# One decoder step: the logits' scaling moved from ScalarE to VectorE, and two weight splits issued later

## What was changed

In the attention step, z (scale and bias applied to the logits in PSUM) is written by a VectorE instruction, `scaled`, where a ScalarE Identity activation wrote it; |z| stays on ScalarE. `scaled` stands after `exponent` in a head's first step, and at the end of a step for the next one. At the start of the projection, `high` of unit D0+2 moves from the residual loop to after it, `low` of D0+2 likewise, and `low` of D0+3 moves from inside `norm(2)` to the general loop at n = 2.

```diff
@@ ScalarE, residual loop
                 square(KD + o, o % 2, Y[:, o, :])
-                if o == UT + 2:
-                    high(D0 + 2, 0, 0, folded=True)
+            high(D0 + 2, 0, 0, folded=True)
             root(2)
@@ ScalarE, exp_logits
-                bias = BIAS[:, k * GRP + g:k * GRP + g + 1]
-                nc.scalar.activation(T[:, 1, q], Z[:, 0, s % 2, q], ACT.Abs, scale=SCALE, bias=bias).then_inc(z_abs, 1)
-                nc.scalar.activation(T[:, 0, q], Z[:, 0, s % 2, q], ACT.Identity, scale=SCALE, bias=bias).then_inc(z_out, 1)
+                nc.scalar.activation(T[:, 1, q], Z[:, 0, s % 2, q], ACT.Abs, scale=SCALE,
+                                     bias=BIAS[:, k * GRP + g:k * GRP + g + 1]).then_inc(z_abs, 1)
@@ VectorE, norm
-            def norm(k, between=None):
+            def norm(k):
...
                 steps.done(V.reciprocal(RS[:], y))
-                if between is not None:
-                    between()
                 steps.done(V.tensor_tensor(t, RS[:], RS[:], ALU.mult))
@@ VectorE, residual loop
                     x1_rest(o - 1)
-                if o == UT + 4:
-                    low(D0 + 2, 0)
             x1_rest(KD - 1)
-            norm(2, lambda: low(D0 + 3, 1))
+            low(D0 + 2, 0)
+            norm(2)
@@ VectorE, attention
+            def scaled(k, g, s):
+                n = k * 16 + 4 * g + s
+                q = slice(FIRST_Q[s], SEQ)
+                dve.wait_ge(z_abs, n + 1)
+                if n:
+                    dve.wait_ge(l_ready, n)
+                V.tensor_scalar(T[:, 0, q], Z[:, 0, s % 2, q], SCALE, BIAS[:, k * GRP + g:k * GRP + g + 1],
+                                ALU.mult, ALU.add).then_inc(z_out, 1)
@@ VectorE, step
                     exponent(*before)
+                if s == 0:
+                    scaled(k, g, 0)
                 if next_unit is not None:
                     low(D0 + next_unit, next_unit % 2)
...
                 sp_rest(k, g, s)
+                if s < 3:
+                    scaled(k, g, s + 1)
@@ VectorE, loop over units
-                next_unit = n + 1 if 3 <= n < D_UNITS - 1 else None
+                next_unit = n + 1 if 2 <= n < D_UNITS - 1 else None
```

## The computation

```python
for layer in range(2):
    u = rms_norm(x, g_pre[layer])
    out = rglru_mixer(u, ...) if layer == 0 else stick_breaking_mixer(u, k_all, v_all, ...)
    x = x + rms_norm(out, g_post[layer])            # after layer 0: x1
    if layer == 0:
        s = rms_norm(x, kv_norm)
        k_new, v_new = s @ w_k, s @ w_v

# stick_breaking_mixer: q, gate = split(u @ w_in), then for each of 4 x 4 heads
z = q @ k.T / sqrt(128) + bias
log_keep = where(mask, log_sigmoid(-z), 0)          # -(max(z, 0) + log(1 + exp(-|z|)))
suffix = reverse_cumsum(log_keep) - log_keep
attn = where(mask, exp(log_sigmoid(z) + suffix), 0)
o = attn @ v
out = (o * silu(gate)) @ w_out
```

## Where the time went without the edit

| | before |
|---|---|
| median of 3 runs | 1835.39 us (1832.14 to 1836.79) |
| profiled execution, own time | 1835.39 us |
| span of the profile | 1833.6 us |
| TensorE (PE) busy | 1745.2 us, 95% |
| VectorE (DVE) busy | 1080.3 us, 59% |
| ScalarE (ACT) busy | 842.1 us, 46% |
| GpSimd (POOL) busy | 229.6 us, 13% |
| mean granted TensorE clock | 0.984 of full speed |

### Its profile

How to read it: one execution, slowest core, us unless ns; L and a number is a source line. 1 busy time by engine, 2 the same in 40 slices (tenths; PEclk the granted TensorE clock), 3 DMA queues, 4 the chain that set the end, 5 groups by cost and what they waited for, 6 DMA issues and landing times.

```text
span 1833.6 us, 35588 instructions
## 1 busy us (share of the span) xinstructions
PE 1745.2 (95%) x14063; PEld 1675.1 (91%) x14063; DVE 1080.3 (59%) x1853; ACT 842.1 (46%) x1310; POOL 229.6 (13%) x173
## 2 busy tenths in 40 slices
PE   6999999999999999996999999999998999999997
PEld 5999999999999999995898999989987888899996
DVE  4766555676567522228667576675766666642366
ACT  4444443344445322223366665666664555622343
POOL 1000000000000010101231322322311111001111
PEclk9999999999999999998999999999989999999997
DMA  7322323332232323236332222222213777622465
GB/s 239 116 75 87 90 81 92 92 92 75 85 92 63 87 84 88 86 86 192 103 93 58 71 70 60 80 58 64 76 50 115 210 232 218 192 80 82 134 184 188
DMA packets 293525, 197.97 MB, mean 108 GB/s; under 512 B 8379, under 2 KB 267579, under 8 KB 293307
## 3 DMA queue, kind: packets, MB, share of 16 engines
q1 hardware_dynamic: 290632, 187.36, 35.2%
q0 software_dynamic: 2720, 8.78, 1.3%
q10 hardware_dynamic: 68, 0.41, 0.1%
HBM read 180.55 MB, written 15.97 MB: 107 GB/s over the span
## 4 chain that ended last, share of the span: by engine, by line
PE 83%; DVE 8%; issue 4%; ACT 4%; DMA 1%; SPq 0%; ACTq 0%; POOL 0%; DVEq 0%
PE PS L720 23%; PE PS L722 23%; PE PS L721 23%; PE Z L983 2%; PE Z L720 2%; PE Z L722 1%; PE Z L721 1%; PE Z L993 1%; DVE WS L1659 1%; DMA xin<-in_x_prompt_dram 1%; PE Z L1017 1%; PE Z L1176 1%; DVE T L1949 1%; DVE T L1950 1%; DVE Y L1917 1%
## 5 line engine op out<-in xcount | busy, mean ns | idle before, releaser
L720 PE MATMUL PS<-U,WS 128*128 128x272 f32 x3680 | 1078.3, 293 | 26.4 <-DVE U L1924 15.1
L722 PE MATMUL PS<-U,WS 128*128 128x272 f32 x3680 | 1067.9, 290 | 0.0
L721 PE MATMUL PS<-U,WS 128*128 128x272 f32 x3680 | 1065.2, 289 | 0.0
L720 PEld LDWEIGHTS PS<-U,WS 128*128 128x128 f32 x3680 | 697.0, 189 | 39.9 <-issue 24.3
L721 PEld LDWEIGHTS PS<-U,WS 128*128 128x128 f32 x3680 | 697.3, 189 | 0.9
L722 PEld LDWEIGHTS PS<-U,WS 128*128 128x128 f32 x3680 | 696.5, 189 | 0.0
L1659 DVE TENSOR_TENSOR WS<-raw,WS 128x1024 fp32r<-128x1024 f32 (+1 forms) x223 | 274.5, 1231 | 379.0 <-ACT WS L1208 376.4
L1208 ACT ACTIVATE WS<-raw 128x1024 fp32r<-128x1024 f32 (+1 forms) x225 | 230.8, 1026 | 487.9 <-PE PS L722 486.1
L633 POOL TENSOR_TENSOR raw<-raw,GN 128x1024 f32<-128x1024 f32 x80 | 156.4, 1955 | 576.6 <-DMA raw<-in_b_w_in_dram 487.6
L642 POOL COPY T<-T 128x544 f32<-128x544 f32 x2 | 1.7, 861 | 611.9 <-ACT T L1347 562.4
L645 POOL TENSOR_TENSOR T<-T 128x544 f32<-128x544 f32 x24 | 34.2, 1426 | 280.4 <-ACT T L1347 280.4
(11 more groups left out here) (286 smaller groups left out, 2073.3 us busy)
## 6 DMA issues: line engine op xcount, KB each, us to landing
raw<-in_a_w_in_dram SPq DMA_DIRECT2D x80, 512.0 KB, 3.8
raw<-in_b_w_in_dram SPq DMA_DIRECT2D x64, 512.0 KB, 4.1
raw<-in_a_w_out_dram SPq DMA_DIRECT2D x32, 512.0 KB, 3.9
KPG<-in_cache_k_dram SPq DMA_DIRECT2D x64, 256.0 KB, 3.0
raw<-in_b_w_out_dram SPq DMA_DIRECT2D x32, 512.0 KB, 4.0
VPG<-in_cache_v_dram SPq DMA_DIRECT2D x60, 256.0 KB, 3.0
RAW<-in_b_w_out_dram SPq DMA_DIRECT2D x12, 512.0 KB, 5.1
scratch_x<-T POOLq DMA_DIRECT2D x16, 272.0 KB, 3.1
```

What stands on the lines that cost most here:

```text
L720: pe.matmul(psum, w_hi, x_hi, start=first, stop=False)
L721: pe.matmul(psum, w_hi, x_lo, start=False, stop=False)
L722: return pe.matmul(psum, w_lo, x_hi, start=False, stop=last)
```

## Measured

Change in run time: +0.75%.

| | before | after |
|---|---|---|
| median of 7 runs | 1832.14 us (1827.96 to 1836.79) | 1846.09 us (1842.26 to 1851.51) |
| ratio, 95% interval | | 1.0075 (1.0053 to 1.0096) |
| span of the profile | 1833.6 us | 1841.7 us |
| VectorE busy | 1080.3 us | 1137.3 us |
| ScalarE busy | 842.1 us | 822.4 us |

The change makes the kernel 0.75% slower, 14 us. The medians of before differ a little from table to table, because every comparison has its own runs of it on the same chip.

A forecast was written before the change was run, and what follows sets the result against it. TensorE, busy 95% of the span, was taken as the bound, so time moves only by its waits. Attention -4.2 and projection start +2.0 gave about -2 us: 1833 us, range 1826 to 1842.

The forecast's parts named there:

- The attention: Attention stage: without the 0.68 us ScalarE read the exp begins 0.38 us earlier; eleven TensorE waits, a gain of 4.2 us.
- the unit that the forecast took as its pattern: Attention unit with two steps: exponent ended at 969.02, exp began at 969.40; VectorE's 0.71 us idle fits the new read.
- The strongest way to the other side: Attention: a quarter of VectorE's some 35 us more work reaches TensorE, giving 1846 us; chance of slower 0.20.
- The added work: VectorE in the attention: some 35 us more work, from new reads of 0.6 to 0.7 us.
- The wait named beside it: At each head's first step, the new read makes the next unit's weight remainder wait for ScalarE; no separate size given.
- The start of the projection: Start of the projection: 1.1 us gained in the residual loop, D0+3's remainder 3.5 us later; about 2 us lost, gain included.
- a 1.1 us gain in the residual loop: Start of the projection: the residual loop loses the 1.13 us remainder of unit D0+2, a gain of 1.1 us.
- a start of D0+3 that comes 3.5 us later: Start of the projection: D0+3's remainder follows the whole norm, strip 0 and key's split, ending at 894.0 instead of 890.45.
- 1.5 us absorbed by a wait that was there anyway: Start of the projection: TensorE already waited up to 1.5 us at the next such unit, so about 2 us should stay.
- The total: Whole kernel: -4.2 + 2.0, about -2 us, so 1833 us, within the spread; chance of same 0.55.

## Review

### Why the prediction was wrong

The main cause of the measured loss (1846.09 against 1832.14 us) is the order on VectorE at each head's first step. The new read of the logits waits there for ScalarE, and the weight remainder (`low`) of the next unit stands behind it. That remainder comes late, so it frees its buffer late, and the gain multiplication on GpSimd that follows the buffer's next load then falls on the remainder after it, which takes up to 2.79 instead of 1.22 us. With the attention part of the change alone the kernel was 0.45% slower (1839.14 against 1830.50 us); with the remainder issued ahead of the read, and nothing else altered, 0.05% (-0.06 to 0.15%). The second cause, 0.26% alone, is the late remainder of D0+3, the fourth weight unit of the second layer's input projection.

1. The attention was forecast as a gain of 4.2 us, eleven waits of TensorE times 0.38 us, because the exp could start without waiting for ScalarE's read of the logits. This step failed: the attention part alone lost 8.6 us. The mechanism exists, at a smaller size. In the trace before, the 0.38 to 0.39 us between the end of the exponent and the exp stands ahead of seven of the eleven waits, all in units with two steps, and after the change it is 0.03 us in these seven units: in the unit that the forecast took as its pattern, the exponent ends at 977.43 us and the exp starts at 977.46. With the gain multiplications cut to one element, the attention part removed seven waits of some 0.34 us, 2.9 us with a smaller rest, and the kernel was 1.8 us faster at the median (1809.34 against 1811.16 us, where the ranges of five runs each just touch). The 4.1 us by which the wait for the split of the attention weights fell in the profile after is no proof of the gain: with z left on ScalarE and only the start changed, that wait was 12.1 us as well, against 16.7 before and 12.6 after.

2. The step took one two-step unit as the pattern for all, looked at VectorE's idle time there (0.71 us, and the new read fitted it), and put the delay of VectorE's other instructions at nothing. There is a loop: a remainder frees its buffer, the next load is issued, some 4 us later GpSimd's multiplication begins and takes 1.92 us, and a remainder that begins within these is stretched. At the fourth head before, the multiplication ended at 1010.63 us and the next remainder began at 1010.82: there was 0.19 us to spare. The change brought the first remainder 1.46 us later behind its exponent, and the next one came 4.65 instead of 6.20 us after its end, in the middle of the multiplication. Of the 16 remainders that follow a head's first one, 14 were stretched instead of 2; in all, 29 remainders instead of 11, by 30.8 instead of 6.9 us, and VectorE's exponents and splits behind them came late: TensorE's wait for the exponent rose from 3.8 to 9.8 us.

3. The strongest way to the other side was put as a quarter of VectorE's 35 us of added work reaching TensorE, with 1846 us, and the remainder's wait for ScalarE at each head's first step was named beside it. The added work was sized right, 37.3 us (the read was taken as 384 to 512 columns; half of the 64 have 256). That the time came out at 1846 us is luck, as the quarter had no part in it: with the same 37.3 us of added work and the other order, the kernel took 1831.46 against 1830.50 us. The wait named beside it was the start of the chain, though its meeting with GpSimd was not foreseen.

4. The start of the projection was forecast as a loss of 2 us: a 1.1 us gain in the residual loop, a start of D0+3 that comes 3.5 us later, 1.5 us absorbed by a wait that was there anyway. These terms were right: 1.1 us gained, TensorE's gap ahead of D0+3 4.9 us longer (3.5 us later after a 1.1 us earlier start makes 4.6), 1.7 us absorbed. The term left out is the clock, as the forecast let the time move by TensorE's waits alone: behind the 5.2 us wait, the granted clock was 0.53 from 893.4 to 900.0 us, which cost 2.7 us in this trace, and 1.3 us in that of the start alone. The start alone made the kernel 0.26% slower (0.15 to 0.37%), 4.4 us at the medians; with D0+3's remainder back inside the norm no loss was left (ratio 0.9990, 0.9977 to 1.0003), and the clock was 1.00 from 880 to 900 us. What the wait and what the slow clock behind it cost was not tried apart.

5. The total was forecast as 2 us less, within the spread, and came out 14 us more. Of these 16 us, the attention makes some 12.8 (a loss of 8.6 for a gain of 4.2) and the start 2.4.

How the loss divides among single collisions was not tried. The trace after is 8 us longer than that before, where the medians differ by 14 us, so the size varies from run to run.

### What to carry to other kernels

Before an instruction is put on an engine that feeds a loop of buffers, see what stands behind it in program order, and whether it waits for another engine: here a 0.48 us read that waited for ScalarE, put ahead of the weight remainder, cost 0.45%, and the same read put behind it 0.05%, within the noise. The late instruction itself need not suffer: here it was the next one that met the work released late. Where VectorE and GpSimd both read SBUF, write down when each of them runs within one period, and how much room is left between them. Price a new TensorE wait with the slower passes behind it.

### What the runs showed of the hardware

- A 128x1024 subtraction on VectorE with both inputs in SBUF took 1.22 to 1.25 us in all cases when GpSimd's multiplication was cut to one element, and up to 2.89 us when it met a whole one. Three reads of the logits from PSUM ran beside a multiplication in the kernel after, and took 484, 619 and 751 ns for 256, 384 and 512 columns, where the others took 482, 616 and 751 ns at the mean. The section "Who interferes with whom" of "SBUF — State Buffer" says in the Trainium skill that a VectorE instruction with at most one SBUF input, outside the modes that use two ports, does not contend; the trace agrees, by these three.
- GpSimd's multiplications cost 1.2%: with each cut to one element the kernel before took 1811.16 against 1831.45 us. The stretch of VectorE's instructions in the attention stage, 33 us over the shortest of the same line and shape, was gone. How much of the 1.2% is the stretch, and how much the earlier weights, was not tried apart.
- TensorE's clock also fell behind waits shorter than the 5.2 us one: in the kernel before, the granted clock was 0.50 from 1355.2 to 1362.0 us, behind gaps of 2.45 and 1.84 us between the starts of matmuls, which began at 1351.4 and 1354.2 us.
